# A gated short convolution beside a GLA head: the gate's column block moved ahead of the two blocks before it, from the second pass on

## The chip, the cores and the metric

The kernel runs on the 8 cores of one Trainium2 chip. Each core takes one prompt of 2048 tokens (one of the batch of 8) and 16 of the 128 sample sequences with 4 new tokens each; the cores exchange nothing. The metric is the device time of the slowest core in microseconds (us).

## The reference

One layer: a norm, one wide input projection, two head groups side by side (gated linear attention and a gated short convolution), one output projection with a residual, a final norm. Cut to what matters:

```
h = rmsnorm(x, norm_gain)
q, k, v, g_gla, gk_lr, u, b_gate, c_gate, g_conv = split(h @ w_in)

# GLA head group: recurrence S_t = diag(a_t) S_{t-1} + k_t^T v_t, o_t = q_t S_t
o, S_new = gla_chunked(q, k, v, gk, S0)
o = rmsnorm(o, gla_norm_gain) * silu(g_gla)

# short convolution group, 512 channels
hc = c_gate * u
hp = concatenate([conv0, hc], axis=1)
yc = sum(conv_w[j] * hp[:, j:j + L] for j in range(3))
yc = b_gate * yc * silu(g_conv)

out = rmsnorm(x + concatenate([o, yc]) @ w_out, final_norm_gain)
```

Outputs are the normed rows of prompt and sample, and the new states of the GLA group and of the convolution.

## The kernel before

**Tiling.** A core goes through its prompt in four passes (`item`, i = 0 to 3) of 512 tokens. The normed input of a pass stands transposed in `hT` (128 rows x 8 x 512 columns, bf16). The projection's 3072 main columns are 24 blocks of 128 weight columns; a block is multiplied by `inproj` (L670) as 8 matmuls of 128 x 512 that accumulate into one PSUM bank of 128 channels x 512 tokens. PSUM has eight such banks.

**A pass.** `item` first makes the low-rank gate, then the g, k, q and v blocks of the GLA head, the state updates, and for each of four chunks of 128 tokens the attention (L892, L906, L910), its mean square (ScalarE square L915, TensorE L917, ScalarE L920 and L921), the product with the gate (L922) and the tile `mixG` (L926). The convolution stands beside it in four quarters (j = 0 to 3) of 128 channels. A quarter multiplies four column blocks, in the order u, C, gate, B:

- u (L936): copied to a buffer `u` by ScalarE (L652) or VectorE (L653).
- C (L943): multiplied with u into `hp` (L944, VectorE), then three taps: L950 (GpSimd or VectorE), L953 and L956 (VectorE).
- gate (L959): `sigmoid` is three ScalarE passes (L657, L658, L659: exponential, logarithm, exponential); VectorE multiplies the bank with it into `f` (L962).
- the taps are multiplied by that product (L964, GpSimd or VectorE).
- B (L966): multiplied with the outcome into `mixC` (L968, VectorE).

Then the output projection (`out_mm`, L680): for each of four token tiles and each half of 512 output columns, eight matmuls, four of `mixG` and four of `mixC`. They are given as two ops, the first seven matmuls and the eighth, since the eighth needs `mixC` of the last quarter. Residual (L689), square (L600), final norm and store follow. The last tile of the last pass goes in four column parts (L719 to L737).

**What sets the order.** The program adds ops with a cost estimate and a key; a planner (`schedule`) builds each engine's queue from them. It takes for each engine the earliest possible op and among those that are ready the one with the lowest key (among equal keys, the one that was added first), and it chooses engine and buffer at that moment. Buffers come from pools: `f`, `u` and the tap buffers share ten of 128 x 512 (`FT`), banks come from the eight of PSUM. Ops of the sample sequences are filler: they may take a buffer only while more than three of `FT` (two of PSUM) are left. Each engine then runs its list in order and waits on semaphores. The keys of pass i start at p0 = 12 + 74 i; a quarter's are kj = p0 + 26 + 11.5 j and up: u kj, C kj + 2, taps kj + 3, gate kj + 4, L964 kj + 5, B kj + 6. The GLA chunks have p0 + 24 + 9 c and up, the output tiles of a pass p0 + 70 and up (those of pass 0, p0 + 76 and up), so that they mix with the next pass.

Of the kernel before, what the change touches and what calls it, by code (L numbers as in the profile page):

```python
# [11 lines left out]
ALU = mybir.AluOpType  # L12
# [398 lines left out]
def build_program():  # L411
# [20 lines left out]
    with ExitStack() as es:  # L432
# [7 lines left out]
        def pool(name, n, shape, dt):  # L440
            return _Pool([_Slot(sb("%s%d" % (name, i), shape, dt), "%s%d" % (name, i)) for i in range(n)])
# [40 lines left out]
        FT = pool("f", 10, [128, 512], F32)  # L482
# [57 lines left out]
        def op(eng, fn, dur, reads, writes, key, fill=False, soft=0.0):  # L540
            return P.add({eng: (fn, dur)}, reads, writes, key, fill=fill, soft=soft)

        def any_op(alts, reads, writes, key, fill=False):
            return P.add(alts, reads, writes, key, fill=fill)
# [106 lines left out]
        def evac(out_fn, bank, W, reads_extra, writes, key, fill=False, dur=0.6, rows=128):  # L651
            any_op({"act": (lambda e: e.copy(out=out_fn(), in_=bank.t[0:rows, 0:W]), dur),  # L652
                    "dve": (lambda e: e.tensor_copy(out=out_fn(), in_=bank.t[0:rows, 0:W]), dur + 0.08)},  # L653
                   [bank.r] + reads_extra, writes, key, fill)

        def sigmoid(bank, f, W, key, dur, fill=False):
            op("act", lambda e: e.activation(out=f.t[:, 0:W], in_=bank.t[:, 0:W], func=AF.Exp, scale=-1.0), dur, [bank.r], [f.r], key, fill)  # L657
            op("act", lambda e: e.activation(out=f.t[:, 0:W], in_=f.t[:, 0:W], func=AF.Ln, bias=1.0), dur, [f.r], [f.r], key, fill)  # L658
            op("act", lambda e: e.activation(out=f.t[:, 0:W], in_=f.t[:, 0:W], func=AF.Exp, scale=-1.0), dur, [f.r], [f.r], key, fill)  # L659

        def inproj(c, hT, key, by_tile=False):
            bank = PS.new()
            if by_tile:
                for t in range(4):
                    ts_ = slice(t * 128, (t + 1) * 128)
                    op("pe", lambda e, ts_=ts_: [e.matmul(out=bank.t[:, ts_], lhsT=w_in_bf[:, c, kc, :], rhs=hT.t[:, kc, ts_],  # L666
                                                          start=(kc == 0), stop=(kc == KC - 1)) for kc in range(KC)], 0.61,
                       [B_win[c].r, hT.R[t]], [bank.r], key - 8 + 2 * t)
                return bank
            op("pe", lambda e: [e.matmul(out=bank.t[:], lhsT=w_in_bf[:, c, kc, :], rhs=hT.t[:, kc, :],  # L670
                                         start=(kc == 0), stop=(kc == KC - 1)) for kc in range(KC)], 1.89,
               [B_win[c].r] + hT.R, [bank.r], key)
            return bank
# [85 lines left out]
        def item(i, base, last, hT):  # L759
# [3 lines left out]
            bank = PS.new()  # L763
# [50 lines left out]
            for p in range(2):  # L814
                bank = inproj(C_K + p, hT, p0 + 6 + 2 * p)
                op("dve", lambda e, bank=bank, p=p: e.tensor_tensor(out=kt[p].t[:], in0=bank.t[:], in1=enb[p].t[:], op=ALU.mult), 0.7,
                   [bank.r, enb[p].r], [kt[p].r], p0 + 6 + 2 * p)
            for p in range(2):
                bank = inproj(C_Q + p, hT, p0 + 10 + 2 * p)
                for hh in range(2):  # L820
                    rows = slice(hh * 64, (hh + 1) * 64)
                    op("dve", lambda e, bank=bank, p=p, hh=hh, rows=rows: e.tensor_tensor(
                        out=qp[p].t[rows, :, hh, :], in0=bank.t[rows, :].rearrange("p (c n) -> p c n", c=4),
                        in1=ebq[p].t[rows, :].rearrange("p (c n) -> p c n", c=4), op=ALU.mult), 0.7,
# [16 lines left out]
            for t in range(4):  # L841
                bank = PS.new()
# [17 lines left out]
            for c in range(4):  # L860
# [5 lines left out]
                if S0 is None:  # L866
                    op("dve", lambda e, su=su, so=so, S1=S1, elb=elb: e.tensor_tensor(
                        out=S1.t[:], in0=su.t[:, so:so + 256].rearrange("p (a n) -> p a n", a=2), in1=elb(), op=ALU.mult), 0.45,
                       [su.r, el.r], [S1.r], p0 + 24 + c)
                else:  # L870
                    tm = SM.new()
                    op("dve", lambda e, su=su, so=so, tm=tm, S0=S0: e.tensor_tensor(
                        out=tm.t[:], in0=su.t[:, so:so + 256].rearrange("p (a n) -> p a n", a=2), in1=S0.t[:], op=ALU.add), 0.45,
# [13 lines left out]
            for c in range(4):  # L887
# [9 lines left out]
                                                                  in1=maskP.unsqueeze(1).broadcast_to([128, 4, 128]), op=ALU.mult), 0.7,  # L897
# [4 lines left out]
                def o_mm(e, ot=ot, am=am, v=v, S0b=S0b, c=c):  # L902
                    ins = []
                    for p in range(2):
# [3 lines left out]
                        for hh in range(2):  # L908
# [10 lines left out]
                f = FT.new()  # L919
# [3 lines left out]
                                                           in0=f.t[:].rearrange("p (h n) -> p h n", h=4), in1=sg.t[:, :, cs], op=ALU.mult)  # L923
# [3 lines left out]
                                                                           in1=f.t[:], op0=ALU.mult, op1=ALU.mult), 0.8,  # L927
# [4 lines left out]
            for j in range(4):  # L932
                kj = p0 + 26 + 11.5 * j
                cb = C_CONV + 4 * j
                cw = prm_t[:, PO_CW + 3 * j:PO_CW + 3 * j + 3]
                bank = inproj(cb, hT, kj)  # L936
                u = FT.new()
                evac(lambda u=u: u.t[:], bank, 512, [], [u.r], kj)
                hp = HP.new(2)
                cin = carry.t[:, j:j + 5:4]  # L940
                any_op({"pool": (lambda e, hp=hp, cin=cin: e.tensor_copy(out=hp.t[:, 0:2], in_=cin), 0.2),  # L941
                        "dve": (lambda e, hp=hp, cin=cin: e.tensor_copy(out=hp.t[:, 0:2], in_=cin), 0.15)}, [carry.R[j]], [hp.R[0]], kj)
                bank = inproj(cb + 1, hT, kj + 2)  # L943
                op("dve", lambda e, hp=hp, bank=bank, u=u: e.tensor_tensor(out=hp.t[:, 2:514], in0=bank.t[:], in1=u.t[:], op=ALU.mult), 0.7,  # L944
                   [bank.r, u.r], [hp.R[1]], kj + 2)
                any_op({"pool": (lambda e, hp=hp, cin=cin: e.tensor_copy(out=cin, in_=hp.t[:, 512:514]), 0.2),  # L946
                        "dve": (lambda e, hp=hp, cin=cin: e.tensor_copy(out=cin, in_=hp.t[:, 512:514]), 0.15)},
                       [hp.R[1]], [carry.R[j]], kj + 2)
                ta, tb = FT.new(), FT.new()
                tap0 = lambda e, hp=hp, ta=ta, cw=cw: e.tensor_scalar(out=ta.t[:], in0=hp.t[:, 0:512], scalar1=cw[:, 0:1], scalar2=0.0,  # L950
                                                                      op0=ALU.mult, op1=ALU.add)
                any_op({"pool": (tap0, 0.75), "dve": (tap0, 0.5)}, hp.R + [prm.r], [ta.r], kj + 3)
                op("dve", lambda e, hp=hp, ta=ta, tb=tb, cw=cw: e.scalar_tensor_tensor(out=tb.t[:], in0=hp.t[:, 1:513], scalar=cw[:, 1:2],  # L953
                                                                                      in1=ta.t[:], op0=ALU.mult, op1=ALU.add), 0.78,
                   hp.R + [ta.r, prm.r], [tb.r], kj + 3)
                op("dve", lambda e, hp=hp, ta=ta, tb=tb, cw=cw: e.scalar_tensor_tensor(out=ta.t[:], in0=hp.t[:, 2:514], scalar=cw[:, 2:3],  # L956
                                                                                      in1=tb.t[:], op0=ALU.mult, op1=ALU.add), 0.78,
                   hp.R + [tb.r, prm.r], [ta.r], kj + 3)
                bank = inproj(cb + 2, hT, kj + 4)  # L959
                f = FT.new()  # L960
                sigmoid(bank, f, 512, kj + 4, 0.62)
                op("dve", lambda e, bank=bank, f=f: e.tensor_tensor(out=f.t[:], in0=bank.t[:], in1=f.t[:], op=ALU.mult), 0.7,  # L962
                   [bank.r, f.r], [f.r], kj + 4)
                pr = lambda e, f=f, ta=ta: e.tensor_tensor(out=ta.t[:], in0=ta.t[:], in1=f.t[:], op=ALU.mult)  # L964
                any_op({"pool": (pr, 1.27), "dve": (pr, 0.7)}, [ta.r, f.r], [ta.r], kj + 5)
                bank = inproj(cb + 3, hT, kj + 6)  # L966
                m = MC.new()
                op("dve", lambda e, bank=bank, ta=ta, m=m: e.tensor_tensor(out=m.t[:], in0=bank.t[:], in1=ta.t[:], op=ALU.mult), 0.7,  # L968
                   [bank.r, ta.r], [m.r], kj + 6)
                mc.append(m)  # L970
            if last:
                bank = PS.new()
# [260 lines left out]
        for i in range(4):  # L1233
            item(i, 12.0 + 74.0 * i, i == 3, [hT0, hT1][i] if i < 2 else item_x(i, 12.0 + 74.0 * i))
# [113 lines left out]
```

How the kernel before makes its waits and increments, by code:

```python
    def replay(self, eng, e):  # L388
        E = self.eng[eng]
        for waits, fn, inc, inc_all in E.ops:
            for sem, val in waits:
                e.wait_ge(sem, val)
            ins = fn(e)
            if not isinstance(ins, (list, tuple)):
                ins = [ins]
            if inc_all:
                for i in ins:
                    i.then_inc(inc[0], inc[1])
            else:
                ins[-1].then_inc(inc[0], inc[1])
        if eng == "sp":
            last = {}
            for (sem, val, _) in self.out_events:
                k = id(sem)
                if k not in last or last[k][1] < val:
                    last[k] = (sem, val)
            for sem, val in last.values():
                e.wait_ge(sem, val)
```

## Time and profile before

| | |
|---|---|
| time, median of 3 runs | 314.95 us (314.92 to 316.96) |
| span of the profiled execution, slowest core (core 6) | 314.3 us |
| spans of all cores | 311.7 to 314.3 us |
| TensorE busy | 291.1 us (93%) |
| VectorE busy | 228.8 us (73%) |
| ScalarE busy | 188.7 us (60%) |
| GpSimd busy | 85.0 us (27%) |

The span is the time from the first to the last instruction on the core that took longest in one profiled execution; the runs are timed as a whole and lie a little above it. An engine's busy time counts its instructions of work, without waits. Matmuls follow each other closer than their own durations, so rows of matmuls overlap by up to one matmul. PE is TensorE, PEld its weight loads, DVE VectorE, ACT ScalarE, POOL GpSimd.

### The profile page before, as it was taken

What the parts mean: (1) busy time and instruction counts of PE and PEld (TensorE: products, weight loads), DVE (VectorE), ACT (ScalarE), POOL (GpSimd) and SP (SyncE); (2) the same over time, 40 slices, a digit from 0 to 9 for tenths busy, and PEclk for the clock granted to TensorE, in tenths of its full rate; (3) what the DMA queues carried; (4) which work ended last, traced back from release to release, by engine and by line L of the source; (5) the groups of instructions that cost most, each with busy time, mean ns of one, the idle gap of its engine ahead of it and who ended that gap; (6) DMA issues with size and microseconds to landing.
All of it is one profiled execution on the core that took longest, in us unless ns stands there. A gap on an engine that the chain in (4) does not pass through costs nothing.

```text
span 314.3 us, 6005 instructions; the slowest of 8 cores (311.7 to 314.3 us)
## 1 busy us (share of the span) xinstructions
PE 291.1 (93%) x1827; PEld 147.3 (47%) x1858; DVE 228.8 (73%) x381; ACT 188.7 (60%) x408; POOL 85.0 (27%) x91
## 2 busy tenths in 40 slices
PE   0499999998999999999999999999999999999990
PEld 0284444554445555654444444445444445454460
DVE  3446756889778888998955958799946628787654
ACT  3618536694664758658528648697329646545264
POOL 2895000132022223240256141003102520111061
PEclk9999999999999999999999999999999999999997
DMA  6999999999135123189996514833524211001506
GB/s 156 206 170 161 163 169 167 288 182 203 64 67 198 71 69 138 31 222 223 219 202 242 146 67 109 267 53 82 129 67 152 83 67 69 19 0 67 202 34 235
DMA packets 33199, 42.91 MB, mean 137 GB/s; under 512 B 14408, under 2 KB 23248, under 8 KB 32784
## 3 DMA queue, kind: packets, MB, share of 16 engines
q1 hardware_dynamic: 28128, 30.42, 34.0%
q0 software_dynamic: 4752, 11.77, 21.9%
q10 hardware_dynamic: 288, 0.35, 0.4%
q8 instruction: 15, 0.25, 0.3%
q14 instruction: 16, 0.13, 0.1%
HBM read 38.10 MB, written 10.95 MB: 156 GB/s over the span
## 4 chain that ended last, share of the span: by engine, by line
PE 88%; issue 3%; ACT 3%; DVE 3%; DMA 2%; ACTq 0%; DVEq 0%
PE ps L670 50%; PE ps L680 15%; PE ps L843 8%; PE ps L646 2%; PE ps L1037 2%; DMA idp_sb<-idp 2%; PE ps L666 2%; DVE hT L648 2%; ACT xs L600 1%; PE ps L910 1%; PE ps L892 1%; PE ps L906 1%; PE ps L917 1%; PE ps L766 1%; PE ps L854 1%
## 5 line engine op out<-in xcount | busy, mean ns | idle before, releaser
L670 PE MATMUL ps<-hT,w_in_bf 128*128 128x512 bf16 x732 | 170.2, 379 | 1.5 <-issue 0.3
L670 PEld LDWEIGHTS ps<-hT,w_in_bf 128*128 128x128 bf16 x752 | 72.0, 98 | 82.5 <-issue 3.0
L700 POOL TENSOR_TENSOR X<-X,fg_sb 128x1024 f32<-128x1024 f32 x14 | 33.0, 2357 | 87.0 <-ACT xs L600 41.2
L600 ACT ACTIVATE xs<-X 128x1024 bf16<-128x1024 f32 x29 | 30.5, 1052 | 26.6 <-DVE X L689 22.1
L657 ACT ACTIVATE f<-ps 128x512 f32<-128x512 f32 (+1 forms) x34 | 19.7, 581 | 25.7 <-PE ps L670 23.4
L680 PE MATMUL ps<-w_out_bf,mixC 128*128 128x512 bf16 (+1 forms) x132 | 35.0, 366 | 0.1
L680 PE MATMUL ps<-w_out_bf,mixG 128*128 128x512 bf16 (+1 forms) x133 | 32.6, 366 | 0.4 <-issue 0.3
L689 DVE TENSOR_TENSOR X<-ps,X 128x512 f32<-128x512 f32 x28 | 18.6, 685 | 16.5 <-PE ps L680 16.4
L843 PE MATMUL ps<-w_v_bf,hT 128*128 128x512 bf16 x125 | 29.3, 379 | 0.2
L658 ACT ACTIVATE f<-f 128x512 f32<-128x512 f32 (+1 forms) x34 | 20.9, 618 | 1.7
L659 ACT ACTIVATE f<-f 128x512 f32<-128x512 f32 (+1 forms) x34 | 20.9, 615 | 1.7 <-ACT f L658 0.4
L680 PEld LDWEIGHTS ps<-w_out_bf,mixC 128*128 128x128 bf16 x136 | 13.2, 98 | 14.1 <-issue 0.2
L680 PEld LDWEIGHTS ps<-w_out_bf,mixG 128*128 128x128 bf16 x136 | 12.9, 98 | 14.1 <-issue 0.8
L843 PEld LDWEIGHTS ps<-w_v_bf,hT 128*128 128x128 bf16 x128 | 12.4, 98 | 14.8 <-issue 0.4
L652 ACT CAST vt<-ps 128x512 bf16<-128x512 f32 x12 | 7.0, 585 | 17.3 <-PE ps L843 17.3
L809 DVE TENSOR_TENSOR sg<-ps,f 128x512 bf16<-128x512 f32 x16 | 10.9, 682 | 7.0 <-ACT f L659 6.9
L646 PE MATMUL ps<-cbf,xs 128*128 128x128 bf16 x64 | 6.4, 264 | 9.5 <-DVE xs L635 9.5
L586 POOL DMA_DIRECT2D w_in_bf<-w_in_l x24 | 13.7, 610 | 4.7 <-DMA X<-x_all 4.7
L946 POOL COPY carry<-hp 128x2 f32<-128x2 f32 x5 | 1.8, 359 | 44.8 <-DVE hp L944 44.8
L941 POOL COPY hp<-carry 128x2 f32<-128x2 f32 x8 | 2.4, 302 | 41.3 <-DVE f L956 41.3
L920 ACT ACTIVATE f<-ps 128x512 f32<-128x512 f32 x16 | 9.5, 594 | 6.4 <-PE ps L917 6.2
L962 DVE TENSOR_TENSOR f<-ps,f 128x512 f32<-128x512 f32 x16 | 10.9, 684 | 3.3 <-ACT f L659 2.8
(183 smaller groups left out, 439.6 us busy)
## 6 DMA issues: line engine op xcount, KB each, us to landing
X<-x_all SPq DMA_DIRECT2D x23, 512.0 KB, 4.9
y<-X SPq DMA_DIRECT2D x14, 512.0 KB, 2.7
w_in_bf<-w_in_l POOLq DMA_DIRECT2D x24, 256.0 KB, 21.6
w_out_bf<-w_out_l POOLq DMA_DIRECT2D x2, 1024.0 KB, 50.0
X<-gla_in SPq DMA_DIRECT2D x8, 256.0 KB, 5.0
gla_s<-X SPq DMA_DIRECT2D x8, 256.0 KB, 4.1
w_v_bf<-w_v_l POOLq DMA_DIRECT2D x1, 1024.0 KB, 23.7
X<-x_all POOLq DMA_DIRECT2D x2, 512.0 KB, 38.7
```

The lines of the kernel that those rows point to most:

```text
L586: dma("pool", lambda e, c=c: e.dma_start(out=w_in_bf[:, c, :, :].rearrange("p k n -> p (k n)"), in_=w_in_d[:, c, :]), B_win[c].slot, [], [ ...
L600: op("act", lambda e: e.activation(out=junk.t[:], in_=src.t[:], func=AF.Square, accum_out=st.t[:, 0:1]), 1.15, [src.r], [junk.r, st.r], ke ...
L646: op("pe", lambda e: [e.transpose(out=trv()[:, kc, :], in_=xs.t[:, kc * 128:(kc + 1) * 128], identity=ident) for kc in range(KC)], 0.61, [ ...
L657: op("act", lambda e: e.activation(out=f.t[:, 0:W], in_=bank.t[:, 0:W], func=AF.Exp, scale=-1.0), dur, [bank.r], [f.r], key, fill)
L658: op("act", lambda e: e.activation(out=f.t[:, 0:W], in_=f.t[:, 0:W], func=AF.Ln, bias=1.0), dur, [f.r], [f.r], key, fill)
L659: op("act", lambda e: e.activation(out=f.t[:, 0:W], in_=f.t[:, 0:W], func=AF.Exp, scale=-1.0), dur, [f.r], [f.r], key, fill)
L670: op("pe", lambda e: [e.matmul(out=bank.t[:], lhsT=w_in_bf[:, c, kc, :], rhs=hT.t[:, kc, :], start=(kc == 0), stop=(kc == KC - 1)) for kc ...
L680: return [e.matmul(out=bank.t[:, 0:n], lhsT=lhs(kc), rhs=w_out_bf[:, hf, kc, cols], start=(kc == 0), stop=(kc == KC - 1)) for kc in range( ...
L689: op("dve", lambda e, bank=bank, hf=hf: e.tensor_tensor(out=xb.t[:, hf * 512:(hf + 1) * 512], in0=bank.t[:], in1=xb.t[:, hf * 512:(hf + 1) ...
L700: op("pool", lambda e: e.tensor_tensor(out=xb.t[:], in0=xb.t[:], in1=fgb.t[:], op=ALU.mult), 2.4, [xb.r, fgb.r], [xb.r], key + 2, fill)
L809: op("dve", lambda e: e.tensor_tensor(out=sg.t[:, h, :], in0=bank.t[:], in1=f.t[:], op=ALU.mult), 0.7, [bank.r, f.r], [sg.R[h]], key)
L843: op("pe", lambda e, bank=bank, t=t: [e.matmul(out=bank.t[:], lhsT=hT.t[:, kc, t * 128:(t + 1) * 128], rhs=w_v_bf[:, kc, :], start=(kc == ...
```

## The change

The gate's block, its sigmoid and its product are added ahead of u in each quarter. Their key is now `kg`: kj - 1 in passes 1 to 3, and the old kj + 4 in pass 0. The ops themselves, their operands and their engines' choices are the same; u, C, the taps, L964 and B keep their keys.

```diff
                 kj = p0 + 26 + 11.5 * j
                 cb = C_CONV + 4 * j
                 cw = prm_t[:, PO_CW + 3 * j:PO_CW + 3 * j + 3]
+                kg = kj - 1 if i else kj + 4
+                bank = inproj(cb + 2, hT, kg)
+                f = FT.new()
+                sigmoid(bank, f, 512, kg, 0.62)
+                op("dve", lambda e, bank=bank, f=f: e.tensor_tensor(out=f.t[:], in0=bank.t[:], in1=f.t[:], op=ALU.mult), 0.7,
+                   [bank.r, f.r], [f.r], kg)
                 bank = inproj(cb, hT, kj)
                 u = FT.new()
                 evac(lambda u=u: u.t[:], bank, 512, [], [u.r], kj)
...
-                bank = inproj(cb + 2, hT, kj + 4)
-                f = FT.new()
-                sigmoid(bank, f, 512, kj + 4, 0.62)
-                op("dve", lambda e, bank=bank, f=f: e.tensor_tensor(out=f.t[:], in0=bank.t[:], in1=f.t[:], op=ALU.mult), 0.7,
-                   [bank.r, f.r], [f.r], kj + 4)
                 pr = lambda e, f=f, ta=ta: e.tensor_tensor(out=ta.t[:], in0=ta.t[:], in1=f.t[:], op=ALU.mult)
```

## Rows read from the trace of the kernel before

**Rows 1.** The page: busy time, matmul and clock rows of 40 slices, chain by engine

```profile
PE 291.1 (93%) x1827; PEld 147.3 (47%) x1858; DVE 228.8 (73%) x381; ACT 188.7 (60%) x408; POOL 85.0 (27%) x91
...
PE   0499999998999999999999999999999999999990
...
PEclk9999999999999999999999999999999999999997
...
PE 88%; issue 3%; ACT 3%; DVE 3%; DMA 2%; ACTq 0%; DVEq 0%
```

**Rows 2.** Busy time by stretch: length, then each engine's busy us (instructions), clock, DMA

```profile
111.00:302.00 191.00, 188.96 (x1124) 91.59 (x1144) 145.51 (x242) 117.09 (x244) 46.12 (x38) 1.00 0.44 120
```

**Rows 3.** TensorE's waits, 111 to 302 us: op <- releaser: us, times, longest

```profile
PE ps L917 <- ACT st L604: 0.5, 1, 0.5
PE ps L670 <- issue: 0.3, 2, 0.2
PE ps L670 <- ACT f L786: 0.2, 1, 0.2
```

**Rows 4.** Busy time of core 4, 111 to 300 us, columns as in rows 2

```profile
core 4: us, PE busy (x) PEld busy (x) DVE busy (x) ACT busy (x) POOL busy (x), PEclk, DMA share, GB/s
...
111.00:300.00 189.00, 188.79 (x1139) 90.92 (x1137) 144.30 (x236) 117.31 (x245) 46.65 (x38) 1.00 0.44 122
```

**Rows 5.** Timeline of TensorE, end of pass 3: start us, us, op, count

```profile
284.26 8.80 PE L670 MATMUL ps<-hT,w_in_bf 128*128 128x512 bf16 x39
292.90 1.03 PE L680 MATMUL ps<-w_out_bf,mixG 128*128 128x512 bf16 x4
...
296.78 1.46 PE L680 MATMUL ps<-w_out_bf,mixC 128*128 128x512 bf16 x6
...
306.31 0.71 PE L680 MATMUL ps<-w_out_bf,mixC 128*128 128x256 bf16 x5
```

**Rows 6.** Timeline of ScalarE, last quarter of pass 3

```profile
291.49 0.60 ACT L657 ACTIVATE f<-ps 128x512 f32<-128x512 f32 x1 [2.87 <-PE ps L670]
292.18 0.63 ACT L658 ACTIVATE f<-f 128x512 f32<-128x512 f32 x1
292.90 0.63 ACT L659 ACTIVATE f<-f 128x512 f32<-128x512 f32 x1
```

**Rows 7.** Timeline of VectorE, last quarter of pass 3

```profile
290.86 0.68 DVE L944 TENSOR_TENSOR hp<-ps,f 128x512 f32<-128x512 f32 x1
...
293.15 0.75 DVE L956 SCALAR_TENSOR_TENSOR f<-hp,idp_sb,f 128x512 f32<-128x512 f32 x1
293.82 0.68 DVE L962 TENSOR_TENSOR f<-ps,f 128x512 f32<-128x512 f32 x1
294.61 0.69 DVE L964 TENSOR_TENSOR f<-f 128x512 f32<-128x512 f32 x1
295.41 0.69 DVE L968 TENSOR_TENSOR mixC<-ps,f 128x512 bf16<-128x512 f32 x1
```

**Rows 8.** Groups by line, 111 to 302 us: count | busy us, mean ns | idle before

```profile
L652 ACT COPY f<-ps 128x512 f32<-128x512 f32 x12 | 7.0, 580 | 4.5 <-PE ps L670 4.2 <-DVE mixC L968 0.3
...
L653 DVE CAST vt<-ps 128x512 bf16<-128x512 f32 x3 | 2.1, 691 | 2.0 <-PE ps L843 2.0
```

**Rows 9.** Timeline of TensorE around its longest wait in passes 1 to 3

```profile
205.59 1.89 PE L670 MATMUL ps<-hT,w_in_bf 128*128 128x512 bf16 x8
207.97 0.38 PE L917 MATMUL ps<-sq,cbf 128*128 128x512 bf16 x1 [0.49 <-ACT st L604]
```

**Rows 10.** Timeline of ScalarE ahead of that wait

```profile
205.91 1.05 ACT L600 ACTIVATE xs<-X 128x1024 bf16<-128x1024 f32 x1
206.86 0.19 ACT L600 ACTIVATION_READ_ACCUMULATOR xs<-X 128x1 f32 x1
206.95 0.19 ACT L604 ACTIVATE st<-st 128x1 f32<-128x1 f32 x1
207.14 0.20 ACT L602 ACTIVATE st<-st 128x1 f32<-128x1 f32 x1
207.25 0.58 ACT L915 ACTIVATE sq<-ps 128x512 bf16<-128x512 f32 x1
```

## The prediction

> **What bounds the kernel now.** I read the page's first lines first. TensorE is busy 93% of the span, VectorE 73%, ScalarE 60%, and the clock row shows full grant in every slice but the last [rows 1], that is the 2.4 GHz level. The two slices in which PE is not near 9 are the ends. The chain that ended last says the same from the other side: 88% of it are matmuls, and no other engine has more than 3% [rows 1]. So this is a kernel that waits for TensorE's columns, and the question for any edit is whether TensorE waits anywhere for the work that the edit touches.
>
> The second view is the table by stages [rows 2]. The edit concerns passes i = 1, 2, 3 only: in pass 0 the gate keeps its key kj + 4 and no op of another kind has the same key behind which it could change places, so everything up to the first convolution column of pass 1 (about 111 us) should be as it was. From 111 to 302 us TensorE is busy 188.96 of 191.00 us, which leaves 2.04 us of idle in the whole stretch that the edit can reach, and part of that are matmuls whose records are missing (1124 matmuls against 1144 weight loads in the same row). VectorE has 145.51 us there (76%), ScalarE 117.09 (61%), GpSimd 46.12 (24%). What is left of the span is ends: the first 26 us, before the PE is filled, and the stretch from the last matmul (306.31 + 0.71 = 307.0 us [rows 5]) to 314.3 us, 7.3 us of norm and store for the last tile.
>
> The third view is the list of waits of TensorE in that stretch [rows 3]: 0.5 us once, for ScalarE (L917, the GLA head's mean square), 0.3 us in two pieces with no releaser, 0.2 us for the L786 exponential at the head of a pass. No L670 or L680 matmul waits for L962, L964 or L968, the ops that the gate's product feeds. Sum 1.0 us. Core 4 is busy 188.79 of 189.00 us from 111 to 300 us [rows 4], so most of this idle time is chance of the execution and not the plan.
>
> **The change, part by part.** It removes and adds no instruction: eight gate matmuls (L670), three ScalarE passes (L657 to L659), one product (L962) per quarter, 12 quarters, before and after. TensorE's sum is unchanged: 40 matmuls stand between 284.26 and 292.90 us (39 with a record), 8.64 / 40 = 0.216 us each [rows 5], whichever of the four blocks comes first. Cost 0.
>
> *What the move does to one quarter.* Take the last one, j = 3 of pass 3, in the timeline. Five blocks run from 284.26 us at 8 x 0.216 = 1.73 us each [rows 5]: the last block of j = 2, then u, the block that is multiplied with u (C), the gate, and B. The gate is third; its first exponential starts at 291.49 us [rows 6]. Gate chain: 291.49 to the end of L962 at 293.82 + 0.68 = 294.50 us [rows 6, 7], 3.01 us. Then L964 at 294.61 and L968 at 295.41 us [rows 7]. After the edit the order is gate, u, C, B, so C is third. Its chain is L944, L950, L953, L956: 290.86 to 293.15 + 0.75 = 293.90 us, 3.04 us [rows 7]. Behind a C block that ends where the gate ended, L944 starts at about 291.5, L956 ends at about 294.5, and L964 and L968 follow as before: L968 at about 295.4 us. That is the point of the case. The gate chain (3.01 us) and the tap chain (3.04 us) are equally long, so the edit swaps which of them is last, and mixC comes at the same time within 0.1 us. The banks of C and B are released no earlier either.
>
> And if mixC came earlier? Behind the last column block TensorE runs the first seven of eight matmuls of three half tiles; three of the six mixC matmuls at 296.78 us are the ones that need mixC 3 [rows 5], about 297.4 us, 1.3 us after L968's end (295.41 + 0.68 = 296.09). The work that hides mixC's latency is these 21 matmuls, and the cover is longer than what it hides. Gain at the end of a pass: 0.
>
> *What moves to another place in a queue.* ScalarE: the three gate passes now stand just behind their block, ahead of u's copy (L652, 0.58 us, on ScalarE in all 12 quarters of the stretch [rows 8]). The passes take from 291.49 to 292.90 + 0.63 = 293.53, 2.04 us [rows 6], while u's block takes 1.73, so u's copy waits at most 0.3 to 0.5 us; its reader L944 also needs C, which is another 1.73 us of TensorE away. Hidden, price 0; where the cover is gone (L944 behind C at once), 0.5 us on a chain on which TensorE doesn't wait. The plan may instead put the copy on VectorE, at 0.69 us each (L653 [rows 8]): 12 x 0.69 = 8.3 us on 145.51 of 191.00, 81%, still below TensorE. No DMA is issued by the moved step, and nothing is moved past SP's or GpSimd's transfers.
>
> *Buffers.* The gate's f is held from its exponential to L964, now through the blocks u and C too and no longer just B: 2 x 1.73 = 3.5 us longer per quarter, in a pool of ten from which the sample's filler work may take only while more than three are free. Filler may therefore move later; TensorE still does it, and its price is zero as long as there is other work to take its place. The gate's PSUM bank is held as before: it is released by L962, 3.0 us behind its block in either order.
>
> *Sum.* Against the execution's own 314.3 us: 0 from matmuls, 0 from mixC, between -1.0 us (all listed waits go [rows 3]) and plus a few waits in new places. The floor of the gain is the whole idle time of the stretch, -2.04 us [rows 2]. For the loss I take as unit the one wait that the order of ScalarE's queue causes now: L917 starts at 207.97 where the block before it had started at 205.59 and takes 1.73 us, so 0.65 us [rows 9]. There ScalarE does a 1.05 us square (L600) ahead of the L915 that TensorE needs [rows 10]. There are 12 such L915 and L917 steps in the stretch, so the other bound is 12 x 0.65 = +7.8 us. I take one listed wait gone and one new, about 0, since the other cores show the plan to be nearly without waits. The median of the three runs is 314.95 us, 0.65 above this execution's span; against it the forecast is 314.9 us.
>
> **The rivals.**
>
> *1. Slower: ScalarE's order.* At L915 / L917 of each chunk, the three gate passes (2.04 us) of the coming quarter now may stand ahead of the square where u's single copy (0.58 us) stood. For it: the trace has this kind of wait once [rows 9]. Against it: ScalarE is 61% busy, the GLA chunk has other column blocks behind it on TensorE, and it is the same three passes that stood in that queue before, one block or two later. It decides from 5 of the 12 chunks on: 5 x 0.65 = 3.25 us, 318.2 us; at 8 of 12, 320.1; at all, 322.7. The Trainium skill, "TensorE: Matmul & The Clock Gate", section "Architectural detail: the array is 16× 32×32, not 1× 128×128", says that ScalarE and VectorE are strict FIFO, so a ready op can't overtake one that waits; this rule speaks against putting a three-op chain ahead. The trace agrees as far as it goes: the L915 at 207.25 us begins behind three small or long ops of other tiles [rows 10].
>
> *2. Slower: the held f buffer.* If the sample's filler is pushed out of pass 1, a head of a pass is bare where it is covered now. The wait for the L786 exponential at such a head was 0.2 us [rows 3]; for 3.2 us more, the whole chain at a pass head (three passes' heads at about 1 us each) would have to be bare. Against it: core 4 has 0.21 us of idle in all [rows 4], and output tiles of the pass before stand there too. About 318.2 us at the point where it decides.
>
> *3. Faster by over 1%.* It needs 3.15 us; all idle time in reach is 2.04 us, so 312.9 us at the best. It would need the unaffected ends to shrink as well. The Trainium skill, "Perfetto Trace Analysis", section "Identifying the Most-Contended Engine", holds that matmul busy time is a bad measure of the distance to the limit and wants weight-load busy time. By it the 47% of weight loads would leave TensorE room. I go by the start-to-start of 0.216 us for 512 columns at full grant, which repeats through the stretch.
>
> *4. The edit changes no order that matters.* TensorE takes the ready op with the lowest key, and near the end of a pass blocks run without anything beside them, so the gate will really come first; but with equal chains the time is that of the first forecast, 314.9 us.
>
> **How the numbers follow.** A measurement of this kernel can tell about 1% (3.15 us) from no change. No change within 1% (the forecast, with rival 4): 0.88. Rival 1: 0.07. Rival 2: 0.03. Rival 3: 0.02. So faster 0.02, same 0.88, slower 0.10. Range: below 314.95 - 2.04 = 312.9 us, above three new waits of 0.65 us, 314.95 + 1.95 = 316.9 us; what lies outside is the 0.12 of the rivals and some of the upper rest of the first case.
>
> **What would show it.** Right: TensorE's busy time from 111 to 302 us within 1 us of 188.96; in the last quarter ScalarE's three gate passes before u's copy, L944 about 0.2 us behind its block, L956 ending about 294.5 and L968 starting near 295.4 us. Wrong on the slower side: waits of L917 for ScalarE more than four times, or of a pass head by over 1 us. Wrong on the faster side: a waiting matmul in the trace before that I put down to a missing record, or a last matmul earlier than 305 us. The forecast as a whole falls if the planner, which takes keys and not traces, moves more than the gate: then busy time in the stretch falls below 187 us.

## The result, and the profile after

The changed kernel takes 318.94 us (median of 4 runs, 318.24 to 320.69), the kernel before beside it 315.83 us (4 runs, 314.92 to 316.96): a ratio of 1.0095, 95% interval 1.0069 to 1.0120. A second comparison gave 1.007, 1.0047 to 1.0094. So the change costs 0.7 to 1.0%, 2 to 3 us: by its medians inside the 1% that the forecast called "no change", but on its slower edge, and 2 us above the top of the range (316.9 us).

Line numbers move: of the last quarter's steps, the gate's product is now L940 (was L962), C times u L950 (L944), the taps L956, L959, L962 (L950, L953, L956), the product L965 (L964), mixC L969 (L968). Lines up to L926 stand where they stood; lines behind the convolution are one further (the sample's L1193 and L1196 were L1192 and L1195).

From the page, slowest core (core 5), busy time:

```profile
PE 292.6 (92%) x1858; PEld 146.6 (46%) x1858; DVE 232.2 (73%) x387; ACT 182.1 (57%) x398; POOL 89.3 (28%) x95
```

TensorE's work is as much as it was (the 1.5 us more in the first figure go with matmul records, 1858 now against 1827 in [rows 1]), but the span is 4.6 us longer than the 314.3 us of before. So the loss is not work of TensorE: it is time in which TensorE waits, or time behind its last matmul. (The page's chain is 77% matmuls now and was 88%. That doesn't size the loss: 11% of the span are 35 us, and the chain runs through two loads of X (6.8 and 7.6 us) that lie beside TensorE's work.) A slowest core also collects chance, so the next views are of core 4, which was almost without idle time before [rows 4], and of the slowest core.

Busy time of core 4 from 111 to 303 us (us, then PE, PEld, DVE, ACT, POOL with instructions, clock, DMA):

```profile
111.00:303.00 192.00, 190.78 (x1152) 92.42 (x1149) 148.39 (x244) 112.23 (x238) 51.80 (x42) 1.00 0.43 119
```

TensorE's waits from 111 to 306 us (op <- releaser: total, times, longest), core 5; core 4 has the last two and nothing else:

```profile
PE ps L917 <- ACT sq L915: 1.4, 1, 1.4
PE ps L680 <- DVE X L1196: 1.0, 1, 1.0
PE ps L670 <- ACT f L920: 0.7, 1, 0.7
PE ps L670 <- DVE mixG L926: 0.4, 1, 0.4
```

Core 4 was idle 0.21 us of 189 [rows 4] and is idle 192.00 - 190.78 = 1.22 us now: 1.0 us more, with two L670 waits as its only entries. All eight cores have these two (the second is 0.7 us on core 6); the waits for L915 (on core 6 too, 0.2 us) and L1196 (on core 3 too) are not on the others. A thing on all cores is the order of the queues; a thing on one or two needs some chance of the execution as well.

**Place 1: pass 1.** TensorE's timeline on core 5 (start us, us, op, count, idle before), the kernel after; then the same two L917 of before, core 6:

```profile
145.00 0.59 PE L917 MATMUL ps<-sq,cbf 128*128 128x512 bf16 x2
146.33 3.61 PE L670 MATMUL ps<-hT,w_in_bf 128*128 128x512 bf16 x16 [0.73 <-ACT f L920]
150.37 1.89 PE L670 MATMUL ps<-hT,w_in_bf 128*128 128x512 bf16 x8 [0.42 <-DVE mixG L926]
```

```profile
140.56 0.38 PE L917 MATMUL ps<-sq,cbf 128*128 128x512 bf16 x1
...
145.33 0.38 PE L917 MATMUL ps<-sq,cbf 128*128 128x512 bf16 x1
145.66 5.34 PE L670 MATMUL ps<-hT,w_in_bf 128*128 128x512 bf16 x24
```

A block of L670 reads only `w_in_bf` and `hT`, both long in place, so it can wait for one thing alone: its PSUM bank. Its releasers say the same. L920 and L926 are the last readers of a chunk's mean square and of its attention output. Before, the two chunks' L917 stood 4.8 us apart; now they are together (x2). By the plan's own assignment both chunks hold two banks each at that time, the sample's products three and the last B block one, which makes eight, and the gate block of quarter 3 finds none free. It starts only when L920 has read one (0.73 us), and the third block of the quarter when L926 has (0.42 us).

**Place 2: the end.** Measured from the start of the last row of matmuls to the end of the span, the tail is 314.3 - 306.31 = 8.0 us before [rows 5] and 318.9 - 309.26 = 9.6 us now. TensorE, core 5:

```profile
295.84 1.03 PE L680 MATMUL ps<-w_out_bf,mixG 128*128 128x512 bf16 x4
...
301.24 1.67 PE L680 MATMUL ps<-w_out_bf,mixC 128*128 128x512 bf16 x7
...
309.26 0.71 PE L680 MATMUL ps<-w_out_bf,mixC 128*128 128x256 bf16 x5
```

VectorE there, core 5:

```profile
293.50 0.69 DVE L940 TENSOR_TENSOR f<-ps,f 128x512 f32<-128x512 f32 x1 [0.15 <-ACT f L659]
294.29 0.75 DVE L926 SCALAR_TENSOR_TENSOR mixG<-ps,idp_sb,f 128x512 bf16<-128x512 f32 x1
294.95 0.68 DVE L950 TENSOR_TENSOR hp<-ps,f 128x512 f32<-128x512 f32 x1
...
298.90 0.69 DVE L969 TENSOR_TENSOR mixC<-ps,f 128x512 bf16<-128x512 f32 x1
302.44 2.48 DVE L689 TENSOR_TENSOR X<-ps,X 128x512 f32<-128x512 f32 x4 [2.84 <-PE ps L680]
```

In [rows 5] six mixC matmuls stood in one row (the third half tile's three, and the three eighth ones); now there are seven, behind four half tiles. So TensorE does the first seven matmuls of a fourth half tile ahead of the first matmul that needs mixC 3. Nothing of this is idle, but the first two tiles are done later, and their residuals come as four in a row. Before, there were three and one:

```profile
297.99 1.89 DVE L689 TENSOR_TENSOR X<-ps,X 128x512 f32<-128x512 f32 x3 [1.88 <-PE ps L680]
301.76 0.69 DVE L689 TENSOR_TENSOR X<-ps,X 128x512 f32<-128x512 f32 x1 [1.89 <-PE ps L680]
```

What that does to the last tile is seen on ScalarE and on the store queues, core 5 after and then core 6 before:

```profile
311.30 0.28 ACT L727 ACTIVATE acc<-acc 128x1 f32<-128x1 f32 x1
311.49 1.14 ACT L705 ACTIVATE X<-X,st 128x1024 f32<-128x1024 f32 x1
312.52 0.28 ACT L727 ACTIVATE acc<-acc 128x1 f32<-128x1 f32 x1
...
314.42 0.36 ACTq L740 DMA_DIRECT2D y<-hT  x1
...
311.56 1.47 SPq L707 DMA_DIRECT2D y<-X  x2
```

```profile
303.77 1.15 ACT L705 ACTIVATE X<-X,st 128x1024 f32<-128x1024 f32 x1
...
310.63 0.36 ACTq L740 DMA_DIRECT2D y<-hT  x1
```

L705 scales a finished earlier tile. It stood at 303.77 us, 2.5 us ahead of the last matmuls; now it stands between two L727 of the last tile, the chain that sets the end. From the last row of matmuls to the last store's issue it was 310.63 - 306.31 = 4.32 us and is 314.42 - 309.26 = 5.16 us, the same to 0.01 us on all eight cores of each kernel; from there to the end of the span 3.7 us and 4.5 us, with two stores of the earlier tiles now issued from 311.56 us on. Together 1.6 us.

### The profile page after: what moved, and what is told of

It reads as the page before. It is cut to its first block, busy times and chain, and to the rows that moved or that the text cites. A ratio compares the mean times of both kernels' runs of the same rounds, so it can differ in the third digit from the quotient of the medians.

```text
span 318.9 us, 6020 instructions; the slowest of 8 cores (313.9 to 318.9 us)
## 1 busy us (share of the span) xinstructions
PE 292.6 (92%) x1858; PEld 146.6 (46%) x1858; DVE 232.2 (73%) x387; ACT 182.1 (57%) x398; POOL 89.3 (28%) x95
## 4 chain that ended last, share of the span: by engine, by line
PE 77%; DMA 7%; issue 5%; DVE 5%; ACT 4%; SPq 0%; DVEq 0%; ACTq 0%
PE ps L670 41%; PE ps L680 16%; PE ps L843 8%; DMA X<-x_all 5%; DMA idp_sb<-idp 2%; PE ps L1038 2%; PE ps L646 2%; PE ps L666 2%; ACT xs L600 1%; PE ps L766 1%; PE ps L917 1%; PE ps L910 1%; PE ps L892 1%; DVE hT L648 1%; PE ps L906 1%
## 5 line engine op out<-in xcount | busy, mean ns | idle before, releaser
L670 PE MATMUL ps<-hT,w_in_bf 128*128 128x512 bf16 x752 | 173.0, 379 | 1.2 <-ACT f L920 0.7
L670 PEld LDWEIGHTS ps<-hT,w_in_bf 128*128 128x128 bf16 x752 | 71.9, 98 | 83.4 <-issue 3.6
L680 PE MATMUL ps<-w_out_bf,mixC 128*128 128x512 bf16 (+1 forms) x136 | 36.0, 367 | 0.0
L680 PE MATMUL ps<-w_out_bf,mixG 128*128 128x512 bf16 (+1 forms) x136 | 33.2, 367 | 1.0 <-DVE X L1196 1.0
L680 PEld LDWEIGHTS ps<-w_out_bf,mixC 128*128 128x128 bf16 x136 | 13.3, 98 | 14.4 <-issue 0.4
L680 PEld LDWEIGHTS ps<-w_out_bf,mixG 128*128 128x128 bf16 x136 | 12.8, 98 | 15.2 <-issue 2.1
L965 POOL TENSOR_TENSOR f<-f 128x512 f32<-128x512 f32 x6 | 8.0, 1332 | 30.7 <-DVE f L962 30.1
L790 DVE TENSOR_TENSOR_SCAN f<-rmp,f 128x512 f32<-128x512 bf16 x8 | 9.6, 1237 | 5.8 <-ACT f L788 5.8
L962 DVE SCALAR_TENSOR_TENSOR f<-hp,idp_sb,f 128x512 f32<-128x512 f32 x16 | 12.8, 803 | 0.9
L950 DVE TENSOR_TENSOR hp<-ps,f 128x512 f32<-128x512 f32 x16 | 11.0, 685 | 3.1 <-PE ps L670 2.3
```

The source lines that it names most:

```text
L680: return [e.matmul(out=bank.t[:, 0:n], lhsT=lhs(kc), rhs=w_out_bf[:, hf, kc, cols], start=(kc == 0), stop=(kc == KC - 1)) for kc in range( ...
```

## The experiments

All lengths below are medians over the eight cores of one profiled execution: the passes 1 to 3, from the first L766 matmul of pass 1 to the last row of matmuls, and the tail, from there to the end of the span. The passes repeat well: the shortest are 228.5 us before (on four cores, within 0.02 us) and 229.5 us in the changed kernel (on three). A tail differs by 0.2 to 1.3 us between the cores of a run, with the time that the last store takes. "Before" has 228.6 and 8.1 us, the changed kernel 229.7 and 9.6 us.

| kernel | gate first in | passes 1 to 3 | tail | time over before, 95% interval |
|---|---|---|---|---|
| e9 | all of passes 1 to 3 | 229.5 | 9.6 | 1.0070 (1.0047 to 1.0094) |
| e1 | pass 1 | 229.5 | 8.0 | 1.0017 (1.0003 to 1.0032) |
| e5 | pass 2 | 228.6 | 8.1 | 1.0002 (0.9985 to 1.0019) |
| e2 | pass 3 | 228.7 | 10.1 | 1.0062 (1.0039 to 1.0086) |
| e10 | pass 3, quarters 2 and 3 | 228.5 | 10.3 | 1.0057 (1.0038 to 1.0076) |
| e11 | pass 3, quarter 3 | 228.9 | 8.1 | 0.9992 (0.9973 to 1.0011) |
| e3 | all, last L926 held back | 229.9 | 7.8 | 1.0059 (1.0026 to 1.0092) |
| e4 | all, L926 held back, three banks kept | 229.7 | 8.1 | 1.0022 (1.0009 to 1.0036) |
| e6 | pass 1, quarter 2 | 228.3 | 8.7 | 0.9992 (0.9980 to 1.0005) |
| e7 | pass 1, quarter 0 | 231.8 | 7.8 | 1.0097 (1.0075 to 1.0119) |
| e8 | none; seven PSUM banks | 231.6 | 8.1 | 1.0128 (1.0103 to 1.0154) |
| e12 | pass 1 quarter 2, pass 2, pass 3 quarters 0 to 2 | 228.4 | 8.5 | 0.9985 (0.9966 to 1.0003) |

**One pass at a time (e1, e2, e5).** The edit in one pass only:

```diff
-                kg = kj - 1 if i else kj + 4
+                kg = kj - 1 if i == 1 else kj + 4
```

with `i == 3` in e2 and `i == 2` in e5.

> The gate first in pass 1 alone. Bank theory (two GLA chunks, the sample's filler and B fill all eight banks at 145 us, so TensorE waits for L920 and L926): both waits of L670 come back on every core, 0.7 and 0.4 us as listed, about 1.2 to 1.5 us from start to start; the end of the kernel is that of before (7.3 us from the last matmul to the end of the span). Time +1.2 us against before, ratio 1.004. Rival (each pass pays alike for a later chain or for ScalarE's order): +1.0 us too, but as waits of L917, and then pass 2 alone must cost the same.

> The gate first in pass 3 alone. End theory (a fourth half tile stands ahead of the matmuls of the last mixC, so the first two tiles finish late and their last work lands in the queues of the last tile): no new wait of TensorE in pass 1; the span ends 8.7 to 8.9 us behind the last matmul where it was 7.3, and four residual adds L689 stand in a row. Time +1.5 us, ratio 1.005. Rival (each pass pays alike): +1.0 us with waits of TensorE inside pass 3 and 7.3 us at the end.

> The gate first in pass 2 alone. Both theories of place (banks in pass 1, the order of the end in pass 3) have nothing here: no listed wait of TensorE above 0.7 us, 228.6 us from the head of pass 1 to the last row of matmuls as before, 8.1 us from there to the end, ratio 1.000. Rival (each pass pays alike, about a third of 3.0 us): +1.0 us, ratio 1.003.

Pass 1 alone has both bank waits on every core and the old tail; pass 3 alone has the whole tail and no new wait that all cores share (one core waits 0.5 us for L926); pass 2 alone has no such wait either, and its time is that of before. The two places add up: passes of 229.5 us (e1) and a tail of 10.1 us (e2) make 239.6 us, against 229.7 + 9.6 = 239.3 us with both.

**The end: which quarter, and what stands in the way (e10, e11, e3).** e10 has `kg = kj - 1 if i == 3 and j > 1 else kj + 4`, e11 `i == 3 and j == 3`. e3 is the changed kernel with one op of VectorE's told not to start in the plan before 291.6 us:

```diff
-                   [f.r, ot.r, prm.r], [m.r], kc_ + 4)
+                   [f.r, ot.r, prm.r], [m.r], kc_ + 4, soft=291.6 if last and c == 3 else 0.0)
```

> The gate goes first only in quarters 2 and 3 of the last pass. Two-place theory: the end's loss belongs to these two, since they bring the mixG product (L926) of the last chunk ahead of the first tap (L950) of the last quarter: 9.5 to 10.4 us behind the last row of matmuls (before 8.1) and no new wait in pass 1, so +1.5 to +2.0 us, a ratio of 1.004 to 1.008. Rival (the whole pass's order is what shifts the last tiles): the end as before, ratio within 0.998 to 1.002.

> The gate goes first only in the last quarter of the last pass, the quarter whose chains the prediction compared. Two-place theory: quarter 2 must move too for L926 to come in the way, so the end is as before, 7.8 to 8.3 us behind the last row of matmuls, ratio 0.998 to 1.002. Rival (the last quarter's own move, the tap chain as the late one, sets the end): about 9.5 to 10 us there, ratio 1.004 to 1.007.

> The changed kernel, all three passes gate first; the planner only may not begin the last L926 (mixG of chunk 3, last pass) before its own time 291.6 us, so that the last quarter's L950 goes ahead of it. End theory: three half tiles, then the last mixC's matmuls, 7.3 us from the last matmul to the end; pass 1's two waits stay. Time 1.5 us below the changed kernel, so +1.4 us against before, ratio 1.004 to 1.005. If the end is not set by that order: no gain, +3.0 us, ratio 1.0095.

VectorE in e11, quarter 3 alone, and the output projection's row on TensorE:

```profile
290.11 0.74 DVE L926 SCALAR_TENSOR_TENSOR mixG<-ps,idp_sb,f 128x512 bf16<-128x512 f32 x1
290.77 0.67 DVE L940 TENSOR_TENSOR f<-ps,f 128x512 f32<-128x512 f32 x1
291.42 0.69 DVE L950 TENSOR_TENSOR hp<-ps,f 128x512 f32<-128x512 f32 x1
...
293.73 0.75 DVE L962 SCALAR_TENSOR_TENSOR f<-hp,idp_sb,f 128x512 f32<-128x512 f32 x1
...
295.38 0.69 DVE L969 TENSOR_TENSOR mixC<-ps,f 128x512 bf16<-128x512 f32 x1
...
296.69 1.46 PE L680 MATMUL ps<-w_out_bf,mixC 128*128 128x512 bf16 x6
```

The same in e10, quarters 2 and 3:

```profile
290.15 0.69 DVE L940 TENSOR_TENSOR f<-ps,f 128x512 f32<-128x512 f32 x1 [0.16 <-ACT f L659]
290.94 0.75 DVE L926 SCALAR_TENSOR_TENSOR mixG<-ps,idp_sb,f 128x512 bf16<-128x512 f32 x1
291.60 0.68 DVE L950 TENSOR_TENSOR hp<-ps,f 128x512 f32<-128x512 f32 x1
...
297.88 1.67 PE L680 MATMUL ps<-w_out_bf,mixC 128*128 128x512 bf16 x7
```

With quarter 3 alone L926 of the last chunk comes ahead of the gate's product, and the row of six is there; with quarter 2 too, L926 comes between the gate's product and L950, and the row has seven. The keys say why quarter 2 matters: the last chunk's attention has p0 + 51 and up (c = 3), and quarter 2's gate block had p0 + 49 + 4 = p0 + 53, behind it, and has p0 + 48, ahead of it. The chunk's steps come later (L926 by 1.0 us in the plan's own estimates), and its last one meets the last quarter's first VectorE step. Quarter 2 alone doesn't do it: e12 moves it and leaves quarter 3, and L705 of an earlier tile is out of the way there as it was before.

In e3 L950 goes ahead of L926, and the tail is that of before on all cores (7.7 to 7.9 us):

```profile
292.68 0.69 DVE L950 TENSOR_TENSOR hp<-ps,f 128x512 f32<-128x512 f32 x1 [0.26 <-PE ps L670]
293.28 0.74 DVE L926 SCALAR_TENSOR_TENSOR mixG<-ps,idp_sb,f 128x512 bf16<-128x512 f32 x1
...
297.95 1.46 PE L680 MATMUL ps<-w_out_bf,mixC 128*128 128x512 bf16 x6
```

That is the whole tail undone by one op's place. In the time it isn't shown: e3's interval is wide and overlaps that of e9, and its slowest cores show waits for L915 and L1196 that others haven't.

**The bank waits (e4, e8).** e4 takes e3's idea (with 290.3 us in place of 291.6) and keeps three banks from the sample's filler, not two; e8 is the kernel before with a bank less.

```diff
-        PS.hold = 2
+        PS.hold = 3
```

```diff
-                    for i in range(8)], True)
+                    for i in range(7)], True)
```

> The changed kernel with the end mended as in the run before (L926 not before 290.3 us), and the sample's filler must leave three banks free instead of two (PS.hold 3). Bank theory: L670's waits for L920 and L926 in pass 1 go, the end is 7.3 us, time within 0.3% of before (-0.5 to +0.5 us). Rival (the f buffers that the gate holds longer, or the chain itself): the 1.2 us in pass 1 stay, ratio 1.004.

> The kernel before with seven PSUM banks in place of eight, nothing else. Bank theory: with one bank less the same kind of waits stands in before's own order, matmuls of L670 that wait for L920, L926 or another last reader of a bank, 1 to 3 us in sum, most of it in pass 1 where the sample's filler holds banks too; the end stays at 8.1 us; ratio 1.003 to 1.009. Rival (banks are not scarce, the waits come from the later chains): no new wait, ratio 1.000.

TensorE in e4, slowest core:

```profile
144.33 0.38 PE L917 MATMUL ps<-sq,cbf 128*128 128x512 bf16 x1
...
150.61 0.38 PE L917 MATMUL ps<-sq,cbf 128*128 128x512 bf16 x1
...
176.79 8.79 PE L670 MATMUL ps<-hT,w_in_bf 128*128 128x512 bf16 x40 [0.98 <-ACT f L786]
```

TensorE's waits in e8 on every core, and then core 2 just after them (columns as in [rows 2]):

```profile
PE ps L670 <- ACT f L786: 1.2, 1, 1.2
PE ps L783 <- ACT f L786: 1.0, 1, 1.0
```

```profile
174.00:177.00 3.00, 2.03 (x6) 0.85 (x8) 2.87 (x4) 2.77 (x7) 0.00 (x0) 0.68 1.07 328
```

In e4 the chunks stand apart again and both waits are gone, on all cores; but the head of pass 2 now waits 0.98 us for a bank that L786 reads last, and passes 1 to 3 are as long as without the edit. In e8 the kernel before has two waits of the same kind on every core, though at the head of pass 2 and not where the changed kernel has them. Its 3.0 us in the table are a median of two groups. Four cores have passes of 230.8 us, 2.3 us more than before. The other four (0, 2, 5 and 6) have 232.4 to 232.5 us: on them the granted clock, 1.00 until then, fell after the waits, to a mean of 0.68 in the row above and 0.75 in the 3 us after it, that is to the 1.2 GHz level for a part of that time. So one bank less costs 2.3 us by its waits, and another 1.7 us where the clock fell. In each of the six runs the slowest core, which gives the time, has a mean clock of 0.989 or 0.990, where most cores have 0.994 to 0.997. So banks are short enough for this plan to lose time by them, which both runs show; that these waits can be had away for good by a rule on banks, none shows.

**One quarter of pass 1 (e6, e7).** `kg = kj - 1 if (i, j) == (1, 2) else kj + 4`, and `(1, 0)`. The first was picked as the quarter that the plan likes best, the second as the one that it likes least.

> The gate first in one quarter only, j = 2 of pass 1. The planner's own last matmul moves 0.8 us earlier than in before (305.25 for 306.04). Theory: TensorE of before has only some tenths of real idle in passes 1 to 3 (core 4: 0.21 us), so no more than 0.2 us can be won: 228.4 to 228.6 us from the head of pass 1 to the last row of matmuls, ratio 0.999 to 1.000. If the planner's clock is right on the chip: 227.8 us, -0.8 us, ratio 0.9975.

> The gate first in one quarter only, j = 0 of pass 1. The planner's own last matmul comes 2.8 us later than in before (308.81 for 306.04). Theory (what the move costs is decided by which banks are taken when the moved block asks, not by how many quarters move): a single quarter costs as much as all four of pass 1 or more, +1 to +2.8 us, as waits of L670 for a bank's last reader in pass 1; the end stays at 8.1 us. Rival (the cost is spread over the quarters): a quarter of pass 1's 1.0 us, +0.25 us, ratio 1.001.

TensorE's waits in e7 that all cores have:

```profile
PE ps L670 <- DVE kT L816: 1.1, 1, 1.1
...
PE ps L1193 <- ACT f L786: 1.0, 1, 1.0
PE ps L680 <- DVE f L940: 0.8, 1, 0.8
```

In the length of the passes this one quarter costs 3.1 us, where all four of pass 1 cost 0.9 (e1), and quarter 2 costs nothing. All three waits are for a bank's last reader; the third names the gate's own product, L940.

**The changed kernel again, and the best mix (e9, e12).**

> The changed kernel itself, so that it stands beside the next three in one set of comparisons. Two-place theory (bank waits in pass 1 for 1.0 us, the end later by 1.5 us, the rest waits of single cores): +2.5 us and up to 1 us of chance, so 1.008 to 1.011 of the time before; the waits behind L920 (0.7 us) and L926 (0.4 us) on all cores again, since they belong to the queues' order, and 9.5 to 10.0 us from the last row of matmuls to the end. If instead the bank waits were chance of the one execution, they are missing on most cores here.

> The gate goes first only where no loss was found: quarter 2 of pass 1, all of pass 2, quarters 0 to 2 of pass 3. Two-place theory: no wait behind L920 or L926 in pass 1 and the end as before (7.8 to 8.3 us), so 0.997 to 1.001 of the time before: all idle time within reach is some 0.3 us. Rival (a gate that comes first has a gain of its own, which the two losses hide): at least 1 us faster, 0.997 or less.

e9 repeats both waits on all eight cores and the tail of 9.6 us; of the waits for L915 and L1196 it has only 0.2 us, on one core. e12, the gate first wherever no loss was found, is 0.15% faster and e6 0.08%, both with 1 in their intervals: no version here beats the kernel before by more than the measurement can tell. Their passes are 0.2 to 0.3 us shorter than before and their tails 0.4 to 0.6 us longer.

## Why the prediction was right and wrong

**Right: no gain.** TensorE's columns are what it said, and the chain lengths of 3.01 and 3.04 us do cancel when the last quarter alone is moved. e11 is that case: the taps end at 293.73 + 0.75 = 294.48 us and mixC starts at 295.38, where the prediction said about 294.5 and 295.4; counted from the first L680 of that row (292.80 us there, 292.90 us before [rows 5]) mixC starts 2.58 us on, where it was 2.51 us. Its time is that of before. The floor of the gain was put at 2.0 us; the best that any run gave is 0.3 to 0.5 us (e6, e12), and neither interval excludes zero.

**Wrong: "mixC comes at the same time within 0.1 us".** Counted from the end of the column blocks (the first L680 of that row), mixC started at 295.41 - 292.90 = 2.51 us before [rows 5, 7] and starts at 298.90 - 295.84 = 3.06 us now, 0.55 us later. The step that failed let L944 start right "behind a C block". VectorE's row of before had a warning in it. There the C block ended at 284.26 + 3 x 1.73 = 289.45 us and L944 started at 290.86, 1.4 us behind it [rows 5, 7], because L926 of the last chunk stood ahead (core 6, before):

```profile
290.20 0.73 DVE L926 SCALAR_TENSOR_TENSOR mixG<-ps,idp_sb,f 128x512 bf16<-128x512 f32 x1
```

It did no harm, since the gate was the later chain. In the changed kernel C is the later one, and L926 (0.66 us from start to start) still stands between it and its first VectorE step, now L950. The three blocks u, C and B start here (core 5):

```profile
290.66 5.34 PE L670 MATMUL ps<-hT,w_in_bf 128*128 128x512 bf16 x24
```

C ends at 290.66 + 2 x 1.73 = 294.12 us and L950 starts at 294.95, 0.8 us later, where the prediction had 0.2. It had not put L926 in VectorE's queue, and it looked at one quarter with its neighbours standing still, while all four were moved.

**Wrong: "the cover is longer than what it hides. Gain at the end of a pass: 0.".** The cover of 1.3 us was read from the trace, and in the trace it is still enough: 0.55 us later and TensorE would not have waited. But the order is not decided by the trace. In the plan's own estimates (not measured times), counted from the first matmul of the output projection, three half tiles last 4.54 us; mixC 3 is due at 4.41 us before, a margin of 0.1 us, and at 4.83 us after, and the planner puts a fourth half tile in the gap (e3 has 4.49 us and no fourth half tile). That cost the tail +1.5 us: e2 and e10 have it, e11 has not, and e3 removes it by one op's place. Of the 1.5 us, 0.84 are the later issue of the last store; the rest is how long that store takes, which varies. The prediction had warned that the planner "takes keys and not traces", but it looked for the effect as idle time of TensorE, and this one has none.

**Wrong: banks, priced at nothing.** The prediction wrote that "The gate's PSUM bank is held as before", 3.0 us behind its block in either order, and had no term for banks in its sum. The 3.0 us were read in the last quarter of pass 3. In quarter 3 of pass 1 the hold is another, on core 1 of the kernel before

```profile
144.22 5.34 PE L670 MATMUL ps<-hT,w_in_bf 128*128 128x512 bf16 x24
...
155.07 0.68 DVE L962 TENSOR_TENSOR f<-ps,f 128x512 f32<-128x512 f32 x1
```

and on core 1 of the changed kernel:

```profile
144.18 3.61 PE L670 MATMUL ps<-hT,w_in_bf 128*128 128x512 bf16 x16 [0.73 <-ACT f L920]
...
149.37 0.69 DVE L940 TENSOR_TENSOR f<-ps,f 128x512 f32<-128x512 f32 x1
```

Before, the gate's block is the third of the row: it ends at 144.22 + 3 x 1.73 = 149.41 us, and its bank is free at 155.75, 6.3 us later. After, it is the first: it ends at 144.18 + 1.73 = 145.91 us, and its bank is free at 149.37 + 0.69 = 150.06, 4.15 us later. So the hold was not 3.0 us in either order, but it did not grow, and it is not what costs. What counts is how many banks are held at the moment when a block asks for one: the gate now asks two blocks earlier, while both chunks still hold two each. No rival had banks, only f buffers. +1.0 us in pass 1, on all cores: e1 shows it alone, e4 moves it to the head of pass 2.

**The sum.** +1.0 and +1.5 us are 2.5 us, 0.8% of 315.8, inside both intervals (0.69 to 1.20% and 0.47 to 0.94%). The profiled slowest core has 4.6 us: the two places' 2.5 or 2.6, the rest is about what the L915 and L1196 waits took on it (1.4 and 1.0 us), of which e9 has 0.2 us, on one core.

**u's copy and ScalarE.** No run sets its price of 0 apart, and nothing in the rows speaks against it. The plan put 9 of the 12 copies on VectorE, which the prediction had as a possibility at 8.3 us for 12:

```profile
L653 DVE COPY f<-ps 128x512 f32<-128x512 f32 x9 | 6.2, 688 | 2.3 <-PE ps L670 2.2
```

6.2 us of VectorE, and its busy time in the stretch rose to 148.39 of 192.00 us (77%) on core 4; before it was 144.30 of 189.00 [rows 4].

**The rivals.** Rival 1, L917 behind ScalarE's order, needed five such waits; there is one on the slowest core (1.4 us), one of 0.2 us on core 6 and none on the six others. It is not what made all cores slower. But that one wait is rival 1's mechanism at work. In the changed kernel's queue the three gate passes of a coming quarter stand ahead of L915 of pass 2's second chunk. On core 5 a load of X came late, and this pushed them back to 208.22 to 210.25 us:

```profile
204.74 1.06 ACT L600 ACTIVATE xs<-X 128x1024 bf16<-128x1024 f32 x1 [2.23 <-DMA X<-x_all]
...
210.15 0.58 ACT L915 ACTIVATE sq<-ps 128x512 bf16<-128x512 f32 x1
```

Core 4 has the same order, waits 0.41 us for that load, and its TensorE doesn't wait. e5 and e12, which move pass 2 as well, have such a wait on one core each (0.8 and 1.6 us), behind a late load of X too, and their times are that of before. The rule behind it, the Trainium skill's "TensorE: Matmul & The Clock Gate", section "Architectural detail: the array is 16× 32×32, not 1× 128×128", that ScalarE and VectorE run strictly in order, did turn out to matter, and at two more places: L705 between the L727 of the last tile, and L926 ahead of L950. Rival 2, the held f buffer, wasn't tried by itself, so its part stays open. No TensorE wait of the changed kernel at a pass head is over 0.5 us; one wait names the sample's filler, L680 for L1196 (1.0 us on core 5, 0.9 us on core 3), and on e9's eight cores it is there once, with 0.2 us. Rivals 3 and 4 fell: the order did matter, and it gained nothing.

**The signs.** None of those named for the slower side came: L917 waits for ScalarE once on the slowest core and not more than four times, and no pass head waits over 1 us. TensorE's busy time from 111 to 302 us is 189.78 us on core 4 and 187.46 us on core 5, so it isn't below 187 us either (core 5 lies outside the 1 us around 188.96 that was named for the right side, by its waits for L915 and L1196). The loss came by two ways for which no sign of the slower side was named.

**What stays open.** Why the plan puts the two chunks of pass 1 together is not traced to one decision; e6 and e7 show only that single quarters go either way (0 and +3 us). Nor is it shown why the last store takes 4.5 and not 3.7 us to land. The nearest thing in the rows is that other stores are issued within 3 us of it, but e6 has the old order and 4.4 us (median of its cores), so this is not all of it.

## What to carry to other kernels

Where a planner builds the queues, ask what a changed key jumps over among all ops of other stages, not only what it does to the chain it stands in: here one gate block passed the last attention chunk, and the damage was in the output projection and the last tile's norm. A margin that decides an order has to be read in the planner's numbers (0.1 us), not in the trace's (1.3 us). And where TensorE is 93% busy with all eight banks in use, count open banks around the move: a waiting matmul whose operands have long been there is, in this kernel, waiting for a bank, and the releaser named beside it is that bank's last reader.

## What the runs showed of the hardware that was not expected

Taking one of eight PSUM banks away cost 1.28% (e8). The trace splits that into waits of 2.3 us, which all cores have, and 1.7 us more on the cores whose granted clock fell to the 1.2 GHz level after these waits. The waits are the same on all eight cores; why the clock fell on four of them and not on the other four isn't shown. The changed kernel's bank waits (0.73 and 0.42 us) left the clock at 1.00.

The Trainium skill, "Perfetto Trace Analysis", section "Optimization Strategy", says that the same gap repeating on the engine that should be saturated can mean that PSUM has no room for the next tile. The traces agree that a missing bank can hold up the next tile, but the shortage looks different here: the gap doesn't repeat along the kernel, it is there once, 0.73 and 0.42 us, and repeats only from core to core.
